# Adding the causal mask of the local attention on VectorE, inside the instruction that finds each head's maximum, in an eight-core decoder layer

**Profile.** One profiled execution on the slowest core, in us unless ns is written; L12 is line 12 of the kernel. 1 busy time (PEld: TensorE's weight loads), 2 busy tenths in 40 slices (PEclk: granted clock), 3 DMA queues, 4 the chain that ended last, 5 costly groups with the idle time before them and its releaser, 6 DMA issues.

```text
span 2605.0 us, 39685 instructions; the slowest of 8 cores (2566.3 to 2605.0 us)
## 1 busy us (share of the span) xinstructions
PE 2381.2 (91%) x13420; PEld 1113.3 (43%) x13678; DVE 1218.5 (47%) x2151; ACT 1019.3 (39%) x2161; POOL 201.2 (8%) x482
## 2 busy tenths in 40 slices
PE   5969578999999699899997999999999999999998
PEld 2434234444444344444443444444444444444443
DVE  2424123565375346436643437445653753654342
ACT  4221012464265145435522426525643652652211
POOL 2010000001001000000020100100010010000000
PEclk9989789999999899999998999999999999999999
DMA  9799886489576953875669664474573655546541
GB/s 187 170 143 168 186 246 190 154 215 285 130 260 173 261 186 103 275 231 171 219 189 281 216 222 173 146 258 178 202 256 117 234 190 223 196 158 237 191 177 65
DMA packets 93636, 512.17 MB, mean 197 GB/s; under 512 B 14160, under 2 KB 14576, under 8 KB 53632
## 3 DMA queue, kind: packets, MB, share of 16 engines
q1 hardware_dynamic: 85184, 454.40, 50.8%
q0 software_dynamic: 7536, 53.61, 13.9%
q10 hardware_dynamic: 720, 1.61, 0.4%
HBM read 500.39 MB, written 93.20 MB: 228 GB/s over the span
## 4 chain that ended last, share of the span: by engine, by line
PE 77%; DMA 11%; DVE 3%; ACT 3%; issue 3%; another core or an unknown queue 2%; SPq 1%; POOL 0%; DVEq 0%; ACTq 0%; POOLq 0%
PE ps L640 39%; PE ps L683 21%; PE ps L764 6%; PE ps L742 4%; DMA xsb<-x_mid 3%; DMA xsb<-x_prompt 2%; DMA ring<-scr_ff 2%; PE psT L802 1%; PE psT L622 1%; DMA wmix<-scr_mi 1%; DMA arena<-swa_kT 1%; DMA mem_p<-xsb 1%; PE ps L779 1%; PE ps L817 1%
## 5 line engine op out<-in xcount | busy, mean ns | idle before, releaser
L640 PE MATMUL ps<-xF,ring 128*128 128x512 bf16 x5133 | 1193.8, 382 | 37.8 <-DVE tb L1286 22.4
L640 PEld LDWEIGHTS ps<-xF,ring 128*128 128x128 bf16 x5280 | 503.8, 98 | 625.8 <-issue 65.3
L683 PE MATMUL ps<-ring,gT 128*128 128x512 bf16 x2569 | 596.2, 383 | 9.2 <-issue 3.1
L1286 DVE SCALAR_TENSOR_TENSOR tb<-tb,ps 128x512 f32<-128x512 f32 x352 | 241.1, 685 | 489.7 <-ACT tb L1027 489.1
L1027 ACT ACTIVATE tb<-ps 128x512 f32<-128x512 f32 x352 | 210.1, 597 | 549.0 <-PE ps L640 535.1
L683 PEld LDWEIGHTS ps<-ring,gT 128*128 128x128 bf16 x2640 | 253.3, 99 | 303.5 <-issue 22.5
L1291 DVE TENSOR_TENSOR gT<-tb,ps 128x512 bf16<-128x512 f32 x330 | 227.1, 688 | 190.9 <-PE ps L640 167.4
L1007 ACT ACTIVATE junk<-ps 128x1024 bf16<-128x1024 f32 (+1 forms) x99 | 101.3, 1023 | 404.9 <-PE ps L683 336.7
L1586 POOL TENSOR_SCALAR stat<-stat 128x1 f32<-128x1 f32 (+1 forms) x200 | 46.4, 232 | 2045.5 <-ACT junk L988 1083.2
L764 PE MATMUL ps<-xM,wmix 128*128 128x512 bf16 x688 | 168.2, 384 | 20.8 <-DMA wmix<-scr_mi 18.0
L1100 ACT ACTIVATE arena<-ps,ust 128x256 bf16<-128x256 f32 (+1 forms) x384 | 175.8, 468 | 26.0 <-DVE ust L1368 25.9
(11 more groups left out here) (194 smaller groups left out, 1631.7 us busy)
## 6 DMA issues: line engine op xcount, KB each, us to landing
ring<-scr_ff SPq DMA_DIRECT2D x238, 1024.0 KB, 7.8
xsb<-x_mid SPq DMA_DIRECT2D x96, 512.0 KB, 5.7
xsb<-x_prompt SPq DMA_DIRECT2D x64, 512.0 KB, 6.0
x_mid<-xsb SPq DMA_DIRECT2D x48, 512.0 KB, 6.8
scr_ff<-w_ff POOLq DMA_DIRECT2D x23, 1024.0 KB, 14.7
wmix<-scr_mi SPq DMA_DIRECT2D x18, 1024.0 KB, 9.9
wmix<-scr_mo SPq DMA_DIRECT2D x18, 1024.0 KB, 9.1
ring<-w_ff POOLq DMA_DIRECT2D x17, 1024.0 KB, 14.7
```

The costliest lines, as they stand in the source:

```text
L640: m = pe.matmul(ps[:, k, :], lhsT=w[:, kc, c0:c0 + 128], rhs=x[:, kc, :], start=kc == 0, stop=kc == 7)
L683: m = pe.matmul(ps[0:pn, pk + half, :], lhsT=lt, rhs=out_piece(n)[:, fc % 4, half * 512:(half + 1) * 512], start=fc == 0, stop=fc == NFC - 1)
L1286: i = dve.scalar_tensor_tensor(out=t, in0=t, scalar=1.0, in1=ps[:, banks_at.get(("g",) + key, 0), :], op0=ALU.add, op1=ALU.mult)
```

**Old kernel.**

| | before |
|---|---|
| time, median of 3 runs | 2609.99 us (2605.0 to 2610.61) |
| span of the profiled execution, slowest core (core 2) | 2605.0 us |
| spans of the eight cores | 2566.3 to 2605.0 us |
| busy on core 2: TensorE matmul | 2381.2 us (91%) |
| VectorE | 1218.5 us (47%) |
| ScalarE | 1019.3 us (39%) |
| GpSimd | 201.2 us (8%) |
| 16 DMA engines, queue 1 and queue 0 | 50.8% and 13.9% of the span |

**Computes.**

```python
def sink_softmax(s, sink, mask):
    s = jnp.where(mask, s, NEG)
    sink = sink.astype(jnp.float32)[:, :, None, None]
    lse = jnp.logaddexp(jax.nn.logsumexp(s, axis=-1, keepdims=True), sink)
    return jnp.exp(s - lse)

def swa_prompt(q, k, v, sinks):
    ...
    s = jnp.einsum('bnqkgd,bnskd->bnkgqs', qb, kk).astype(jnp.float32) * (HEAD_DIM ** -0.5)
    rel = (jnp.arange(S)[:, None] + S) - jnp.arange(2 * S)[None, :]
    band = (rel >= 0) & (rel <= WINDOW)
    blk_ok = (jnp.arange(nb)[:, None, None] > 0) | (jnp.arange(2 * S)[None, None, :] >= S)
    mask = (band[None] & blk_ok)[None, :, None, None]
    p = sink_softmax(s, sinks.reshape(SWA_KV_HEADS, SWA_GROUP), mask)
    o = jnp.einsum('bnkgqs,bnskd->bnqkgd', p.astype(v.dtype), vv)
```

**Modification.** The two identity matmuls of a unit go, and the score matmuls start their banks themselves. In place of one reduction over four heads and three small instructions, VectorE runs four instructions, one per head. Each adds the mask (bf16, in SBUF) to the head's scores in PSUM, negates the sum, writes it back to PSUM, and reduces it by the minimum, starting from the negated sink. Its result is the bias that the exponentials need, and ScalarE takes the exponentials with scale -1. One small instruction is left for the sink's term. ScalarE is now released after each pair of heads, and takes the sink's exponential with the second pair. The memory units are computed as before.

```diff
+    sinkn = sb("sinkn", [128, 8])
...
-                m0 = 128 if blk(t, a) == 0 else 0
-                for b in SB:
-                    pe.matmul(ps[:, b, :].rearrange("p (b k) -> p b k", b=2)[:, :, m0:256], lhsT=ident[:],
-                              rhs=bass.AP(mask, m0, [[256, 128], [0, 2], [1, 256 - m0]]), start=True, stop=False, skip_group_check=True)
...
-                                      start=False, stop=True, skip_group_check=True)
+                                      start=True, stop=True)
...
-            max_done.wait_ge(act, (t, u))
+            max_done.wait_ge(act, (t, u, half))
...
-            if kind == "swa" and half == 0:
+            if kind == "swa" and half == 1:
+                max_done.wait_ge(act, (t, u, "s"))
...
-                i = act.activation(out=Pb[:, u % 2, c, c0:256], in_=sc, func=AF.Exp, bias=st[:, 0, c:c + 1], accum_out=st[:, 3, c:c + 1])
+                i = act.activation(out=Pb[:, u % 2, c, c0:256], in_=sc, func=AF.Exp, scale=-1.0 if kind == "swa" else 1.0,
+                                   bias=st[:, 0, c:c + 1], accum_out=st[:, 3, c:c + 1])
...
-                sc = ps[:, SB[0]:SB[1] + 1, :].rearrange("p a (b k) -> p (a b) k", b=2)[:, :, c0:256]
-                i = dve.tensor_reduce(out=st[:, 4, :], in_=sc, axis=AX.X, op=ALU.max)
...
+                for c in range(4):
+                    h = 4 * (c // 2) + 2 * jp + c % 2
+                    sc = ps[:, SB[c // 2], (c % 2) * 256 + c0:(c % 2 + 1) * 256]
+                    i = dve.tensor_tensor_reduce(out=sc, in0=sc, in1=mask[:, c0:256], scale=-1.0, scalar=sinkn[:, h:h + 1], op0=ALU.add,
+                                                 op1=ALU.min, accum_out=st[:, 0, c:c + 1])
+                    if c % 2:
+                        max_done.then_inc(i, (t, u, c // 2))
+                max_done.wait_ge(dve, (t, u, 1))
...
-                i = dve.tensor_tensor(out=mx, in0=mx, in1=sk, op=ALU.max)
...
-                dve.tensor_tensor(out=st[:, 1, :].rearrange("p (a b) -> p a b", a=2), in0=sk, in1=mx, op=ALU.subtract)
-                i = dve.tensor_scalar(out=st[:, 0, :], in0=st[:, 4, :], scalar1=-1.0, scalar2=None, op0=ALU.mult)
+                i = dve.tensor_tensor(out=st[:, 1, :].rearrange("p (a b) -> p a b", a=2), in0=sk,
+                                      in1=st[:, 0, :].rearrange("p (a b) -> p a b", a=2), op=ALU.add)
+                max_done.then_inc(i, (t, u, "s"))
...
+    mybir.codegen_inst_isa_subclasses(nc)
```

More of the change, by code:

```diff
@@ L1355, in maxes @@
                 c0 = 128 if blk(t, a) == 0 else 0
-                sc = ps[:, SB[0]:SB[1] + 1, :].rearrange("p a (b k) -> p (a b) k", b=2)[:, :, c0:256]
-                i = dve.tensor_reduce(out=st[:, 4, :], in_=sc, axis=AX.X, op=ALU.max)
-                l_done.then_inc(i, (t, u, "mx"))
-                l_done.wait_ge(dve, (t, u, "mx"))
-                sk = bass.AP(sinkb, 2 * jp, [[8, 128], [4, 2], [1, 2]])
-                mx = st[:, 4, :].rearrange("p (a b) -> p a b", a=2)
-                i = dve.tensor_tensor(out=mx, in0=mx, in1=sk, op=ALU.max)
-                l_done.then_inc(i, (t, u, "m"))
-                l_done.wait_ge(dve, (t, u, "m"))
-                dve.tensor_tensor(out=st[:, 1, :].rearrange("p (a b) -> p a b", a=2), in0=sk, in1=mx, op=ALU.subtract)
-                i = dve.tensor_scalar(out=st[:, 0, :], in0=st[:, 4, :], scalar1=-1.0, scalar2=None, op0=ALU.mult)
+                for c in range(4):
[6 more added lines that the diff above has]
+                max_done.wait_ge(dve, (t, u, 1))
+                sk = bass.AP(sinkb, 2 * jp, [[8, 128], [4, 2], [1, 2]])
+                i = dve.tensor_tensor(out=st[:, 1, :].rearrange("p (a b) -> p a b", a=2), in0=sk,
+                                      in1=st[:, 0, :].rearrange("p (a b) -> p a b", a=2), op=ALU.add)
+                max_done.then_inc(i, (t, u, "s"))
             else:
@@ L1370, in maxes @@
                                       axis=AX.X, op=ALU.max, negate=True)
-            max_done.then_inc(i, (t, u))
+                max_done.then_inc(i, (t, u, 0))
+                max_done.at[(t, u, 1)] = max_done.at[(t, u, 0)]
         def norm(t, u):
@@ L1556, in dve_program @@
         c_in[2].wait_ge(dve, "sinks")
+        i = dve.tensor_scalar(out=sinkn[:], in0=sinkb[:], scalar1=-1.0, scalar2=None, op0=ALU.mult)
+        set_dve.then_inc(i, "sinkn")
+        set_dve.wait_ge(dve, "sinkn")
         set_up.wait_ge(dve, "all")
```

**Outcome.** The kernel now needs 1.0% less time.

The changed kernel takes 2579.33 us (median of 4 runs, 2573.63 to 2587.11) where the kernel before took 2608.37 us beside it. The ratio is 0.9895, with a 95% interval of 0.9877 to 0.9913: 27.4 us faster, between 22.7 and 32.1. The span of the profiled execution is 2577.3 us on its slowest core, core 5.

A forecast was written before the change was run, and what follows sets the result against it. TensorE was taken to bound the kernel, at 77% of the chain of waits. Removing 128 identity matmuls gives 27.2 us, less 1 us for new waits: 2610 - 26 = 2584 us, between 2571 and 2607 us.

The forecast's parts named there:

- TensorE bounds the kernel around the change, so its matmul time lies on the path: Local units, 470 to 2304 us: TensorE makes up 77% of the chain of waits, one matmul group following the other.
- The price of one matmul by its distance to the next, 0.216 us, and not by its modelled busy time: Identity matmuls on TensorE: 1.73 us / 8 = 0.216 us per 512 columns, not the 37.6 us busy time given for 128.
- All 27.2 us of it come off the path: TensorE, 128 identity matmuls removed: 124 x 0.216 + 4 x 0.108 = 27.2 us leaves the path; weight loads worth nothing.
- A unit costs VectorE between 1.5 and 2.9 us: VectorE, local units: four 256-column passes, each 0.343 to 0.685 us, and one small instruction replace 1.70 us of work.
- the -10 to +77 us of the forecast: VectorE as a whole: predicted change in its time over 64 units, from units of 1.5 to 2.9 us.
- The longer VectorE units stay hidden, but for 1 us of new waits: VectorE's changed units were expected to stay hidden; 1 us was taken off the gain for new waits.
- VectorE, busy for 47% of the span, has room for longer units: VectorE: busy 47% of the span, its reductions seldom ending a wait of TensorE, so its change should stay hidden.
- The strongest way to the other side: Masked reductions at 1 us each, VectorE 2.5 us more per unit, a quarter of 160 us reaching TensorE: about 2623 us.

**Why the forecast came out nearly right.**

The main cause of the gain is TensorE's own time in the 128 identity matmuls that added the mask. Taken out of the kernel before, with nothing else changed, they made it 22.2 us faster (17.5 to 26.6) of the 27.4 us (22.7 to 32.1) that the whole change gained. Put back into the changed kernel, they left 6.0 us of the gain. The forecast of 26 us less, 2584 us in place of the measured 2579.33 us, came close to the sum, and in part by luck: two of its terms were off by about 5 and 7 us, and they made up for each other.

- **TensorE bounds the kernel around the change, so its matmul time lies on the path: right in the main.** With one set of the identity matmuls put back into the changed kernel, two further sets, 256 matmuls, cost 52.4 us, 0.205 us each, and in the chain of waits six in a row took 1.29 us, 0.215 us each. But in a trace of the kernel before TensorE also stood idle for 86 of the 1828 us of the stage of the local units.
- **The price of one matmul by its distance to the next, 0.216 us, and not by its modelled busy time: right.** By the groups' busy time of 37.6 us for 128, three sets of them put into the changed kernel would have cost 113 us; they cost 73.8 us (1.0178 - 0.9895 = 0.0283 of 2608.4 us). The Trainium skill, in "TensorE: Matmul & The Clock Gate", section "Back-to-back issue gap", puts the isolated gap of a matmul of N columns at full clock at N / 2.4 + 2.5 ns, which is 216 ns for 512 columns; the trace agrees with 215 to 216 ns. The same section of the Trainium skill tells of 131 ns for such a matmul in a sustained stream; the streams in the chains here take 215 to 216 ns a matmul, and the measurement decides.
- **All 27.2 us of it come off the path: too much, by about 5 us.** Removed from the kernel before, the matmuls were worth 22.2 us, and 27.2 us lie just outside the interval; put back into the changed kernel they cost 0.9977 - 0.9895 = 0.0082, or 21.4 us. On one core the stage of the local units had 24 us less of busy TensorE, but its idle time rose from 86.2 to 97.5 us: a TensorE that comes round sooner waits longer for what is not yet done, 6.4 us of it for ScalarE, 2.3 us for VectorE and 2.0 us for DMA.
- **A unit costs VectorE between 1.5 and 2.9 us: right.** It measured 1.97 us in place of 1.74 us. VectorE's busy time rose by 18 us on the same core, from 1218.1 to 1236.3 us, within the -10 to +77 us of the forecast.
- **The longer VectorE units stay hidden, but for 1 us of new waits: wrong, and the term has the other sign.** With the matmuls in place, VectorE's new form alone made the kernel 6.0 us faster (3.1 to 8.9). It releases ScalarE, that is lets it start, after two heads: the waits of the exponentials and their table loads for VectorE fell from 97.3 to 59.8 us. With the release put back behind all four heads the gain fell by 5.5 us, and on the cores with the longest stage TensorE's waits for ScalarE went from between 21.8 and 24.8 us to between 28.4 and 36.5 us. But the intervals of that run and of the changed kernel overlap, so that it is likely and not shown that the release is the whole of it.
- **VectorE, busy for 47% of the span, has room for longer units: wrong.** Four more passes per unit, some 99 us of VectorE, cost 42.5 us when they stood ahead of the release of ScalarE, and 29.5 us (of 97) behind it, with results that nothing reads. In both runs what stands behind the passes in VectorE's order comes late, and TensorE's waits for VectorE in the stage rose by 16 to 17 us. Its waits for ScalarE, whose exponentials free the banks of the next scores late, rose by 16 us with the passes ahead and by 9 us with them behind. The other 7 to 8 us are TensorE's own clock: with more idle time it stood at 1.2 GHz for some 72 us of the stage in place of 58 us.
- **The strongest way to the other side, that slow masked passes hold VectorE 2.5 us more per unit and a quarter of it comes back as waits of TensorE: the share was of the right order, the duration was not.** Where VectorE's time was lengthened, 31 to 43% came through. But the forecast put a masked pass at 1 us for this way, and the passes start 0.40 us apart, so that the extra time was 0.23 us per unit.

What stays open is how much of the 6.0 us is the release, and whether the 5 us between 27.2 and 22.2 are all in the waits above: the waits are from single executions, and the interval of the 22.2 us reaches to 26.6 us. A lower clock is hardly the reason: averaged over the cores and the runs behind the ratio it was 0.9736 with the matmuls out and 0.9739 in the kernel before on the same chip.

**What to carry to other kernels.**

Where one engine is on the path for nearly the whole stage, instructions taken off it are worth at most about their distance to the next instruction in the chain, times the count: here 22.2 us of 27.2 us, as the engine then waited longer for others. The group's busy time, 37.6 us, overstates it for these pipelined matmuls. Before work is moved to another engine, two things are to be asked: what waits for its result, and what stands behind it in its order. A share of half the span says nothing of either: here a microsecond more on VectorE cost 0.31 us when nobody waited for its result, and 0.43 us when ScalarE did. So a move that lengthens a unit is likely best cut into pieces that release the next engine early; the form that did so here was worth 6.0 us although it kept VectorE busy for longer.

**What the runs showed of the hardware.**

The masked pass with its reduction, 128 x 256 in float32 from PSUM and back, takes 0.482 us and is followed by an accumulator read of 0.141 us; the next pass starts 0.40 us after the one before, so the read runs beside it. Small instructions of 0.16 us cost by their waits: where one waits by semaphore for the result of the other they start 0.27 us apart (1607.77 and 1608.04), without a wait 0.08 us (1608.04 and 1608.12). That is why four passes and one small instruction, 1.97 us, come close to one reduction and three small ones, 1.74 us.

More waits can cost TensorE clock as well as time, though it is busy for some 90% of the span. With VectorE's passes doubled it was idle for 119.5 us of the stage of the local units in place of 88.8 us; the time at the lower of its two levels, 1.2 GHz, went from 58 to 72 us, and the same matmuls kept it busy for 7 us longer.
